# Residual scale and norm affine folded into the down sums of the FFN passes

**Profiler page.** One profiled execution on the slowest core, in us unless ns is written; L12 is line 12 of the kernel. 1 busy time (PEld: TensorE's weight loads), 2 busy tenths in 40 slices (PEclk: granted clock), 3 DMA queues, 4 the chain that ended last, 5 costly groups with the idle time before them and its releaser, 6 DMA issues.

```text
span 3455.6 us, 62200 instructions; the slowest of 8 cores (3437.9 to 3455.6 us)
## 1 busy us (share of the span) xinstructions
PE 3333.7 (96%) x20492; PEld 1863.4 (54%) x20492; DVE 2155.3 (62%) x3439; ACT 1377.5 (40%) x2340; POOL 247.5 (7%) x464
## 2 busy tenths in 40 slices
PE   7999999999999999989999999989999999999998
PEld 3555555555555565555555555545555555554454
DVE  2233655666676654262223899999865899996225
ACT  2111477767686663151112521252563321354113
POOL 0000000000000000000000000000000000000010
PEclk9999999999999999999999999999999999999999
DMA  7455467656553746433343545644354244425443
GB/s 143 68 88 87 69 119 133 100 103 114 96 91 57 129 81 106 69 55 53 58 69 66 86 81 85 83 73 80 62 86 84 46 80 80 70 39 124 83 79 92
DMA packets 91589, 291.13 MB, mean 84 GB/s; under 512 B 12560, under 2 KB 33552, under 8 KB 84880
## 3 DMA queue, kind: packets, MB, share of 16 engines
q0 software_dynamic: 73408, 266.53, 46.8%
q1 hardware_dynamic: 17872, 20.63, 2.1%
HBM read 543.17 MB, written 10.46 MB: 160 GB/s over the span
## 4 chain that ended last, share of the span: by engine, by line
PE 82%; DVE 6%; issue 5%; ACT 3%; DMA 3%; SPq 0%; DVEq 0%; ACTq 0%; POOLq 0%
PE ps L813 78%; DMA GU<-wgu 2%; PE ps L895 1%; DVE xres L1346 1%; PE ps L865 1%; DVE xres L1308 1%; PE ps L850 1%; DVE xres L1340 1%; DVE xbf L1353 1%; DMA arena<-win 1%; SPq L1660 0%; DMA xres<-x 0%; DVE arena L1464 0%; DVE arena L1545 0%; ACT xbf L1067 0%
## 5 line engine op out<-in xcount | busy, mean ns | idle before, releaser
L813 PE MATMUL ps<-xbf,GU 128*128 128x392 bf16 (+2 forms) x10240 | 1848.4, 341 | 57.2 <-ACT xbf L1006 20.9
L813 PEld LDWEIGHTS ps<-xbf,GU 128*128 128x128 bf16 x10240 | 997.7, 98 | 853.6 <-issue 77.6
L813 PE MATMUL ps<-H,DN 128*128 128x392 bf16 (+2 forms) x5120 | 930.1, 339 | 4.3 <-DVE H L1298 2.6
L1013 ACT ACTIVATE SG<-ps 128x392 f32<-128x392 f32 (+2 forms) x640 | 329.1, 516 | 1468.7 <-PE ps L813 1377.8
L1298 DVE TENSOR_TENSOR H<-SG,ps 128x392 bf16<-128x392 f32 (+2 forms) x640 | 374.2, 586 | 678.4 <-PE ps L813 641.7
L813 PEld LDWEIGHTS ps<-H,DN 128*128 128x128 bf16 x5120 | 496.5, 98 | 401.4 <-issue 11.8
L1545 DVE SCALAR_TENSOR_TENSOR arena<-arena,vecs_sb 128x1152 f32<-128x1152 f32 (+4 forms) x600 | 622.3, 1068 | 8.4 <-ACT arena L1223 3.6
L1308 DVE SCALAR_TENSOR_TENSOR xres<-ps,xres 128x448 f32<-128x448 f32 (+2 forms) x640 | 375.7, 589 | 299.5 <-PE ps L813 296.5
L813 PE MATMUL ps<-xbf,arena 128*128 128x384 bf16 (+4 forms) x2304 | 367.9, 311 | 10.4 <-DVE xbf L1353 4.0
L1571 POOL DMA_DIRECT2D GU<-wgu x256 | 135.9, 531 | 2148.5 <-PE ps L813 2059.3
L813 PEld LDWEIGHTS ps<-xbf,arena 128*128 128x128 bf16 x2304 | 188.4, 97 | 164.6 <-issue 20.1
(11 more groups left out here) (119 smaller groups left out, 1753.1 us busy)
## 6 DMA issues: line engine op xcount, KB each, us to landing
GU<-wgu POOLq DMA_DIRECT2D x256, 512.0 KB, 6.2
DN<-wdn POOLq DMA_DIRECT2D x128, 512.0 KB, 11.0
arena<-win POOLq DMA_DIRECT2D x40, 1024.0 KB, 10.4
arena<-wp POOLq DMA_DIRECT2D x24, 512.0 KB, 6.4
arena<-wout POOLq DMA_DIRECT2D x10, 1024.0 KB, 9.7
xres<-x SPq DMA_DIRECT2D x4, 896.0 KB, 13.8
y<-xres SPq DMA_DIRECT2D x8, 448.0 KB, 2.6
xres<-x SPq DMA_DIRECT2D x4, 784.0 KB, 22.0
```

Of the source, the lines that this page charges most:

```text
L813: ins = pe.matmul(out, left(k), right(k), start=k == 0, stop=k == 7)
L1013: act.activation(sg_at(p, j, f), bank("gate", p, j, f)[:, :n], AF.Silu).then_inc(sem["silu"], 1)
```

**Old kernel.**

| what | value |
|---|---|
| time, median of 2 runs | 3454.93 us (3454.51 to 3455.34) |
| the profiled execution's own time | 3457.11 us |
| its span on the slowest core (all cores 3437.9 to 3455.6) | 3455.6 us |
| TensorE products busy | 3333.7 us, 96% |
| VectorE busy | 2155.3 us, 62% |
| ScalarE busy | 1377.5 us, 40% |
| chain of work that ended last, by engine | TensorE 82%, VectorE 6%, issue 5%, ScalarE 3%, DMA 3% |
| all gate, up (10240) and down (5120) products | 1848.4 and 930.1 us |
| VectorE, down sum (L1308), 640 | 589 ns each |
| VectorE, input times ALPHA (L1288), 10 | 994 ns each (median) |
| ScalarE, bf16 rows (L1067), 114 | 701 ns each |

**Reference program.**

```python
ALPHA = (2 * DEPTH) ** 0.25          # sqrt(2)

def layer_norm(x, g, b):
    mu = jnp.mean(x, -1, keepdims=True)
    var = jnp.mean(jnp.square(x - mu), -1, keepdims=True)
    return (x - mu) * lax.rsqrt(var + LN_EPS) * g + b

def swiglu(x, w_gate, w_up, w_down):
    return (jax.nn.silu(x @ w_gate) * (x @ w_up)) @ w_down

for i in range(DEPTH):               # 2 layers
    x = layer_norm(ALPHA * x + 0.5 * swiglu(x, ...), ln_g[i, 0], ln_b[i, 0])
    m = hgrn2_mixer(x, ...) if i % 2 == 0 else conv_mixer(x, ...)
    x = layer_norm(ALPHA * x + m, ln_g[i, 1], ln_b[i, 1])
    x = layer_norm(ALPHA * x + 0.5 * swiglu(x, ...), ln_g[i, 2], ln_b[i, 2])
```

**Modification.**

- The input is no longer multiplied by ALPHA on VectorE (`alph` is gone).
- ScalarE's `nxr` is made only for stages 1 and 4, whose rows the mixers add to. For stages 2, 3 and 5, which FFN passes add to, `xres` keeps the normalised rows without weight and bias.
- An FFN pass's first down sum (`g == 0`) is `x * (ALPHA * weight) + product` (or `x * ALPHA + product` on the input), its last (`g == 3`) is `(product + ALPHA * bias) + x`, and the two between are plain additions.
- The one half of the FFN is put into the SwiGLU rows (`hmul`), ahead of the bf16 rounding.
- `UNIT`, `HEAD` and `MODE` have other values, and so the scheduler finds another order. In `MODE` the later tiles of stage 1 go from `px` to `pqxe`, the earlier ones of stage 5 from `pq` to `pqx`, those of stage 6 from `px` to `pxe`.

```diff
--- before.py
+++ after.py
@@ -43,8 +43,8 @@
 HW, NHB = 448, 24
 PT = 0.3
 NARROW = 6
-UNIT = [4.0, 0.6, 0.3, 4.8, 0.5, 0.1, 0.8, 1.1]
-HEAD = {'pe': -0.5, 'act': -0.7, 'dve': 0.0}
+UNIT = [1.1, 3.1, 0.3, 17.7, 0.5, 0.1, 0.5, 3.8]
+HEAD = {'pe': 0.0, 'act': -0.7, 'dve': -0.5}
 assert all(sum(n for _, n in x) == T for x in (FT, HT, CT))
 
 LNG, LNB, LBO, NGO, BAO, BGO, WDWO, BDWO, CLGO, CLBO, B2O, NV = 0, 48, 96, 120, 121, 129, 137, 385, 393, 401, 409, 417
@@ -57,8 +57,12 @@
 LNI = {1: 0, 2: 1, 3: 2, 4: 3, 5: 4, 6: 5}
 
 
-MODE = {1: ('pqxe', 'px'), 2: ('pqxe', 'pq'), 3: ('pxe', 'pe'), 4: ('pxe', 'pqe'), 5: ('pq', 'px'), 6: ('px', 'pqe'), 7: ('p', 'e')}
+MODE = {1: ('pqxe', 'pqxe'), 2: ('pqxe', 'pq'), 3: ('pxe', 'pe'), 4: ('pxe', 'pqe'), 5: ('pqx', 'px'), 6: ('pxe', 'pqe'), 7: ('p', 'e')}
 HALF = {1: 3, 2: 4, 3: 3, 4: 3, 5: 4, 6: 3, 7: 4}
+
+
+
+SCALED = (1, 4)
 
 
 def mode_of(s, i):
@@ -271,8 +275,8 @@
 
     def xr_from(s, t0, n, c):
         if s == 0:
-            return [("alph", i, c // 4 * 4) for i in under(0, t0, n)]
-        return [("nxr", s, i, c) for i in under(s, t0, n)]
+            return [("castv" if c % 4 < 2 else "casta", i, c // 2 * 2) for i in under(0, t0, n)]
+        return [("nxr", s, i, c) if s in SCALED else xb_name(s, i, c) for i in under(s, t0, n)]
 
     def load_x(i, after=()):
         n = FT[i][1]
@@ -286,8 +290,6 @@
                 st("act", ("casta", i, c0), act_us(2 * n), [("ldx", i, c0 // 4 * 4)])
             else:
                 st("dve", ("castv", i, c0), dve_us(2 * n, 2), [("ldx", i, c0 // 4 * 4)])
-        for c0 in (0, 4):
-            st("dve", ("alph", i, c0), dve_us(4 * n, 2), [("castv", i, c0), ("casta", i, c0 + 2)], rank=1.0)
 
 
     def norm(s, i, z_from):
@@ -341,7 +343,8 @@
                     st("dve", name, dve_us(n, 2), [z], rank=0.2)
                 else:
                     st("act", name, act_us(n, 2), [z], rank=0.2)
-                st("act", ("nxr", s, i, c), act_us(n, 2), [name], rank=0.4)
+                if s in SCALED:
+                    st("act", ("nxr", s, i, c), act_us(n, 2), [name], rank=0.4)
 
 
     state = {"unit": None}
@@ -766,9 +769,11 @@
 
             for i in under(s, t0, n):
                 if s == 0:
-                    e.wait_ge(*done("alph", i, c // 4 * 4))
+                    e.wait_ge(*done("castv" if c % 4 < 2 else "casta", i, c // 2 * 2))
+                elif s in SCALED:
+                    e.wait_ge(*done("nxr", s, i, c))
                 else:
-                    e.wait_ge(*done("nxr", s, i, c))
+                    e.wait_ge(*done("nxv" if "x" in mode_of(s, i) and c % 4 != 3 else "nxa", s, i, c))
 
         def z_rows(e, s, i, c):
 
@@ -1280,13 +1285,6 @@
                 w8.wait_ge(*done("ldx", i, c0 // 4 * 4))
                 dve.tensor_copy(xbf[:, c0:c0 + 2, t0:t0 + n], xres[:, c0:c0 + 2, t0:t0 + n]).then_inc(sem["castv"], 1)
 
-            def alph(i, c0):
-                t0, n = FT[i]
-                x = xres[:, c0:c0 + 4, t0:t0 + n]
-                w8.wait_ge(*done("castv", i, c0))
-                w8.wait_ge(*done("casta", i, c0 + 2))
-                dve.tensor_scalar(x, x, ALPHA, None, ALU.mult).then_inc(sem["alph"], 1)
-
             def hmul(p, j, f):
                 n = FT[f][1]
                 w8.wait_ge(*done("silu", p, j, f))
@@ -1295,17 +1293,26 @@
                     _, wp, wj, wf = prior("h", p, j, f)
                     for d in range(8):
                         w8.wait_ge(*done("down", wp, wj // 8, wf, d))
-                dve.tensor_tensor(h_at(p, j, f), sg_at(p, j, f), bank("up", p, j, f)[:, :n], ALU.mult).then_inc(sem["hmul"], 1)
+                dve.scalar_tensor_tensor(h_at(p, j, f), sg_at(p, j, f), 0.5, bank("up", p, j, f)[:, :n], ALU.mult, ALU.mult).then_inc(sem["hmul"], 1)
 
             def dadd(p, g, f, d):
                 t0, n = FT[f]
-                x = xres[:, d, t0:t0 + n]
+                x, b, src = xres[:, d, t0:t0 + n], bank("down", p, g, f, d)[:, :n], PASSES[p][4]
                 w8.wait_ge(*done("down", p, g, f, d))
                 if g == 0:
-                    x_sum(w8, PASSES[p][4], t0, n, d)
+                    x_sum(w8, src, t0, n, d)
                 else:
                     w8.wait_ge(*done("dadd", p, g - 1, f, d))
-                dve.scalar_tensor_tensor(x, bank("down", p, g, f, d)[:, :n], 0.5, x, ALU.mult, ALU.add).then_inc(sem["dadd"], 1)
+                if src:
+                    w8.wait_ge(*done("vA"))
+                if g == 0:
+                    at = LNG + (src - 1) * 8 + d
+                    dve.scalar_tensor_tensor(x, x, vecsA[:, at:at + 1] if src else ALPHA, b, ALU.mult, ALU.add).then_inc(sem["dadd"], 1)
+                elif g == 3 and src:
+                    at = LNB + (src - 1) * 8 + d
+                    dve.scalar_tensor_tensor(x, b, vecsA[:, at:at + 1], x, ALU.add, ALU.add).then_inc(sem["dadd"], 1)
+                else:
+                    dve.tensor_tensor(x, b, x, ALU.add).then_inc(sem["dadd"], 1)
 
 
             def npair(s, i, c0):
@@ -1551,7 +1558,7 @@
                 x_sum(w8, 4, t0, n, d)
                 dve.scalar_tensor_tensor(x, bank("p2", i, d)[:, :n], vc(B2O + d), x, ALU.add, ALU.add).then_inc(sem["p2add"], 1)
 
-            take = dict(ones=ones_, consts=consts, vA=vA, lbs=lbs, castv=castv, alph=alph, hmul=hmul, dadd=dadd, npair=npair, nsqp=nsqp, nvar=nvar, nsub=nsub, nmul=nmul,
+            take = dict(ones=ones_, consts=consts, vA=vA, lbs=lbs, castv=castv, hmul=hmul, dadd=dadd, npair=npair, nsqp=nsqp, nvar=nvar, nsub=nsub, nmul=nmul,
                         nxv=nxv, nyv=nyv, s0=s0, scz=scz, km=km, scan=scan, sub=sub, qr=qr, kr=kr, scm=scm, km4=km4, sc=sc, st=st, krs=krs, om=om, ob=ob, oadd=oadd,
                         flip=flip, hz=hz, glu=glu, wtap=wtap, wred=wred, tap=tap, p2add=p2add)
             for kind, *key in P.order["dve"]:
```

**Estimate beforehand.** TensorE was taken to bound the kernel, busy 3333.7 of 3455.6 us, leaving only idle time to win. Savings of 5 + 1.5 + 7 = 13.5 us off 3454.9 gave 3441 us, range 3418 to 3463 us.

**Effect.** Change in run time: +0.41%.

The changed kernel takes 3471.54 us (median; 3456.71 us for the kernel before beside it). The ratio of the two, over undisturbed runs, is 1.0041, with a 95% interval of 1.0030 to 1.0053: about 14 us slower. Medians here are of all runs, while ratios, and the microseconds worked out from them, leave out the runs in which a whole die ran at a lower clock, so the two can differ by a few us.

What follows compares the result with a forecast made beforehand.

Steps and rivals of the forecast that it cites:

- The order: On TensorE: the replanned order may move late tiles' recurrence work into the 8.7 us gap and small gaps, saving 7 us.
- VectorE's edits: On VectorE: alpha scalings lie off the path; the two other edits keep their count and cost the same, 586 ns each.
- Half of the 10.0 us: TensorE's waits for ScalarE's bf16 rows, 10.0 us: with 136 residual activations removed, 5 us counted as saved.
- Eight variance products fewer: On TensorE, two tiles of stage 1 lose four variance products each, at 0.18 us: 1.5 us saved.
- The way to the other side: Convolution: VectorE, 95 to 99% busy, gets about 12 us more bf16 rows; one more stage-end gap makes 3467 us.

**Why the prediction was wrong.**

The prediction was 3441 us, 14 us faster; the kernel became 14 us slower, 3471.54 us beside 3456.71. The main cause is the new order of the work, about 8 us: with the changed instructions in the old order the kernel took 3465.35 us, 0.18% over the kernel before and not 0.41%, and with nothing but the rank of the second pass's first units lowered from 3.1 to 1.1 in the changed kernel it took 3464.50 us, 0.19% over, so that this one number gives back what the old order does. The second cause is the operand of the down sums, about 6 us. The steps, one by one:

- *The order was said to give 7 us.* This step failed, and in sign. The prediction expected that recurrence work would fill the 8.7 us gap ahead of the fourth pass; that gap is unchanged. In place of it the stretch from the second to the third pass grew by 20 us (558.9 us for 538.6, mean of eight cores), of which the next stretch gave back 8. With the rank at 3.1 the order may put small steps of the recurrence ahead of gate and up units that would be ready up to 3.1 planned us sooner, so TensorE stands where they come late: one wait of 3.82 us behind five residual rows and a table load of ScalarE is new, and the granted clock, full on all cores from 400 to 480 us before, was 0.89 there on the slowest core. Of the 20.5 us lost more in the stretch, 14.5 are idle and 6.0 are clock; half of that idle time is in gaps of over 2 us (8.9 us for 1.5, mean of eight cores). With the rank lowered the stretch took 550.9 us, 8.0 less, and the kernel 7.6 us less. That the rank does it is shown; that it does it by these waits and the clock is read from the traces, not isolated.
- *VectorE's edits were said to cost nothing.* This holds for the SwiGLU rows (587 ns for 586) and failed for the down sums. The prediction looked at the kind of operation and not at the operand: 240 of the 640 sums now read a value per partition from `vecsA` and take 648 ns for 589, 14 us of VectorE in all. The operand put into the kernel before, alone, cost 0.21%, about 7 us; with the operand taken out of the changed instructions in the old order the ratio was 0.9997. So half of their extra time reaches the end. TensorE's waits grew by 5.5 us with the operand, 3.8 of them for a norm's paired rows and squares and for the last down sums ahead of it, and 1.5 for SwiGLU rows, which VectorE makes too. The Trainium skill's page "VectorE: DVE Perf Modes", section "Scalar operands", says that a scalar operand is either a constant in the instruction or read per partition; here the second form costs 57 to 60 ns an instruction.
- *Half of the 10.0 us that TensorE waits for ScalarE's bf16 rows was said to be saved.* It was 10.9 us afterwards. Fewer residual rows save nothing that can be measured: 136 rows fewer made ScalarE 99 us less busy, and in the old order, with the operand left out as well, the change of the time was -0.03%, within an interval of -0.16 to +0.09%; the wait was 9.3 us there for 9.7 before (means of eight cores). The prediction had named the cause itself, ScalarE being busy for 40% of the span, and then booked 5 us all the same.
- *Eight variance products fewer, 1.5 us:* the count held (20484 products for 20492); their time was not measured alone.
- *The way to the other side* was put in the convolution, at 3467 us. The size came close, the place did not: idle from the sixth to the seventh pass, where the convolution's first half ends, rose from 12.0 to 15.4 us (12.2 with the old order), a fifth of the loss. Nor were VectorE's extra bf16 rows the reason: with the constants of before on the changed steps, and so without these rows, it was 15.4 us as well.

**What to carry to other kernels.**

Where a program's whole order comes out of a scheduler, treat an edit as two changes, the instructions and the order, and measure the first in the old order: here the two had to be told apart to see that the instructions cost 6 us and the order 8. Do not trust the scheduler's own forecast within one per cent: by its plan the changed kernel ended 3 us after the kernel before (3435.1 and 3432.3 us) and, with the second pass's first units at rank 1.1, 5 us before it (3427.5 us); on the chip they ended 14 and 7 us after it. The plan knows neither the clock nor the longer sums. When arithmetic is folded into an instruction that is there anyway, price the operand form and not only the count, and ask whether the work that disappears was ever waited for.

**What the runs showed of the hardware.**

- An operand read per partition adds 57 ns to a `scalar_tensor_tensor` of 392 to 448 columns with a PSUM source (646 for 589 ns, in one kernel, on tiles of the same sizes).
- One core of each pair (0 and 1, 2 and 3, 4 and 5, 6 and 7) is 11 to 18 us behind the other in the undisturbed runs, and which one is late changes from run to run. In the kernel before, cores 0 and 1 took 3455.6 and 3443.2 us, cores 2 and 3 took 3440.2 and 3453.5; in the changed kernel 3456.4 and 3472.6, 3468.3 and 3454.1. The time is thus that of a late one, and a gain has to be read from late and early cores apart. On the changed kernel's core 1, the late one, TensorE waits 7.8 us for the recurrence's weights (4.6 for `win`, 3.2 for `wout`); on core 0 it waits 3.0 us. The Trainium skill's page "HBM Reference", section "Specifications (TRN2)", says that the two cores of such a pair share the bandwidth of their memory. That this sharing makes one of them late is argued, no run isolates it.
